# A decoder step on eight cores: joint first units, later turns and decay products, sample products in parts

## The chip, the cores and the metric

One Trainium2 chip; the program runs on all 8 cores, and each core computes the whole key side again for the tokens that come before its own block, so no core waits for another. The metric is the device time of the slowest core, in microseconds (us). The engines are named as the profile names them: PE (TensorE), PEld (its weight loads), DVE (VectorE), ACT (ScalarE), POOL (GpSimd) and SP (SyncE, which only issues DMAs here).

## What is computed

One layer of a hybrid trunk, cut to what the change touches. A core owns 128 prompt tokens (BLK) and 8 sample tokens (ST), together N = 136. For the up to 896 tokens before its own it needs only their contribution to the recurrent state.

```
h  = x * rsqrt(mean(x*x) + eps) * norm_mix            # RMSNorm, one scale per token
p  = h @ w_in                                          # 256 ka, 512 fb, 16 low rank columns matter for earlier tokens
log_alpha = log_sigmoid((lra) @ w_a2 + b_a) / 16       # group A, two tiles of 128 channels (SA = 2)
f  = lb + (1 - lb) * sigmoid(fb);  kb = 1 - f          # group B, four tiles (HB = 4)
S_t = diag(a_t) S_{t-1} + k_t v_t^T;  o_t = S_t^T q_t  # per head, prompt from zero, samples from a given state
o  = head_rmsnorm(o) * silu(g);  x = x + o @ w_o;  x = x + SwiGLU(RMSNorm(x));  y = RMSNorm(x)
```

## The kernel before, in words

Every engine has its instructions written out by hand in one stream, and semaphores join the streams; nothing is scheduled by a planner. A wait holds back everything that stands behind it on its engine. SP issues all weight and token loads in the order of the list `UNITS` into eleven slots of SBUF; a load waits until what its slot held is consumed.

**Key phase** (the first quarter of the span, the part that the change rewrites). The earlier tokens come in blocks of 256, 256, 256 and 128 tokens (`NT`), the last block together with the core's own 136 tokens (264 columns). For each block the kernel wants six key tiles of 128 channels by the block's tokens. Each fp32 product is made of three fp32r products (`three`, L1249 to L1251: high by high, high by low, low by high), over 8 row blocks, so a tile is 24 matmuls. ACT makes the high part of an operand (L588 for the token columns X, L571 for the key weights W), DVE the low part (L867, L881). The stages of one block are:

- `rows` (ACT, L633 to L604): square sums of the tokens' rows R, then the inverse root, which gives a scale per token; `diagonals` (DVE, L921) puts it on a diagonal, and `spread_scales` (PE, L1311) multiplies by ones to lay it out along the free axis; `spread_read` (ACT, L680) copies it to `rsb`.
- `gate_columns` (DVE, L983 to L965): the four group B tiles times the scale, then the low rank rows (L987), which `decay_rows` (PE, L1349, L1350) multiplies by w_a2.
- ACT: sigmoid of group B (L592 to L596) and its log (`log_f`, L704); `log_gate` (L609 to L615) for group A; DVE sums the logs along the tokens (`scans`, L1035), ACT takes their exponentials (L723, L727), DVE multiplies keys by them (L1055, L1062). `key_columns` (DVE, L995) reads the two group A tiles.
- `turn_block` (PE, L1303) transposes the finished keys of a block; `turned` on ACT (L648, L649) and DVE (L901) makes high and low parts of them, `kt_hi` and `kt_lo`.

The stages of neighbouring blocks overlap: while PE makes the tiles of block i, ACT and DVE work on block i-1. PE's order in block i is: four group B tiles, spread(i), one group A tile, low rank(i), one group A tile, turn(i-1), decay(i). For the last block the tiles go one to a bank in the order of `LAST_TILES`, with the low rank product sixth, and each bank is read by DVE (L1020, L1016). The scale of the own tokens comes from a row load of its own (`ROWS_OWN`), two squares on ACT (L623, L624), two small diagonals on DVE (L914, L915) and two small products on PE (L1314, L1315).

**Start.** PE runs 14 warming products on ones (L1336), the low rank product of the first half of the columns X0 (L1330), 8 more warming products, and then the products of block 0, row by row as DVE's low parts come. X0 and W0 are two units of 1 MB each.

**Afterwards.** Own projections Q, V (`own_unit`, L1285); eight `m_tile`s (kt times the T units) with eight pieces of the local attention between them; one of these is `o_s`, the sample tokens' outputs: part 0 multiplies the state (L1541, 8 columns) and part 1 the sample attention (L1492, 8 rows and 8 columns), eight matmuls each. Then gates, the output projection, the feed-forward layer (L1275, L1276, L1640), and the last scale (L1241) with two output DMAs from SP.

## Time and profile before

| | us |
|---|---|
| median of 3 runs (380.67 to 380.84) | 380.84 |
| the profiled execution, its own time | 380.78 |
| its span on the slowest core (6) | 379.0 |
| spans of the eight cores | 375.8 to 379.0 |
| PE busy | 370.9 (98%) |
| DVE, ACT, POOL busy | 186.5, 168.9, 53.5 |

The span runs from a core's first instruction to its last; the time of the execution lies 1.8 us above it. Positions below are microseconds from the start of the span. PEclk is the granted clock of PE as a share of 2.4 GHz: 1.00 is 2.4 GHz, 0.50 is 1.2 GHz.

### The profile page before, as it was taken

The page shows a single profiled execution, that of the slowest core. Times are in us where ns is not written, and L with a number is a line of the kernel's source. Part 1 is how long each engine was busy: PE and PEld are TensorE (multiplying, and loading weights), DVE is VectorE, ACT ScalarE, POOL GpSimd, SP SyncE. Part 2 cuts the span into 40 slices and gives each one's busy share as a digit, 9 for nine tenths or more (in the row PEclk, how much of TensorE's full clock was granted, in tenths as well). Part 3 has the DMA queues.
Part 4 walks back from the last instruction along what each step waited for, and adds up shares of the span by engine and source line. Part 5 has one row for each costly group of instructions (what it writes and reads, how often), then busy time and mean ns, then how long its engine had stood idle before and what let it go on. Part 6 is the DMA issues. An engine that isn't in the chain of part 4 may idle for free.

```text
span 379.0 us, 7020 instructions; the slowest of 8 cores (375.8 to 379.0 us)
## 1 busy us (share of the span) xinstructions
PE 370.9 (98%) x3040; PEld 351.5 (93%) x3040; DVE 186.5 (49%) x278; ACT 168.9 (45%) x258; POOL 53.5 (14%) x69
## 2 busy tenths in 40 slices
PE   8999999999999999999999999999999999999994
PEld 7899989889999988888888989999999999999994
DVE  0676777695737312124101124689787878311113
ACT  1785899884754031211200145357765666120000
POOL 0000000002109940000000030051211121110010
PEclk9999999999999999999998999999999999999998
DMA  7979634300687505323102699769999997639201
GB/s 187 317 258 259 243 107 173 105 7 0 227 271 261 202 3 210 110 104 105 57 16 97 195 310 330 316 179 331 328 332 358 343 323 260 202 112 304 85 2 59
DMA packets 12432, 72.84 MB, mean 192 GB/s; under 512 B 1520, under 2 KB 1904, under 8 KB 5360
## 3 DMA queue, kind: packets, MB, share of 16 engines
q1 hardware_dynamic: 12096, 71.53, 56.2%
q0 software_dynamic: 160, 0.79, 0.5%
q8 instruction: 24, 0.39, 0.4%
q14 instruction: 8, 0.07, 0.1%
q10 hardware_dynamic: 144, 0.07, 0.1%
HBM read 71.03 MB, written 1.34 MB: 191 GB/s over the span
## 4 chain that ended last, share of the span: by engine, by line
PE 95%; DVE 3%; issue 1%; DVEq 0%; ACT 0%; POOL 0%; POOLq 0%
PE ps L1275 16%; PE ps L1249 12%; PE ps L1250 11%; PE ps L1285 11%; PE ps L1251 11%; PE ps L1640 11%; PE ps L1276 6%; PE ps L1595 3%; PE ps L1336 3%; PE ps L1481 2%; PE ps L1485 1%; PE ps L1330 1%; PE ps L1303 1%; DVE kb L1055 1%; DVE hx L1192 1%
## 5 line engine op out<-in xcount | busy, mean ns | idle before, releaser
L1275 PE MATMUL ps<-hx,w_hi 128*128 128x272 f32 x352 | 83.8, 336 | 0.2 <-DVE hx L1192 0.2
L1276 PE MATMUL ps<-hx,w_lo 128*128 128x136 f32 x352 | 79.6, 226 | 0.0
L1276 PEld LDWEIGHTS ps<-hx,w_lo 128*128 128x128 f32 x352 | 67.2, 191 | 0.0
L1275 PEld LDWEIGHTS ps<-hx,w_hi 128*128 128x128 f32 x352 | 66.3, 188 | 0.4 <-DVE hx L1192 0.4
L1168 DVE TENSOR_TENSOR w_lo<-raw,w_hi 128x2048 fp32r<-128x2048 f32 x22 | 53.5, 2435 | 17.9 <-ACT w_hi L804 17.9
L804 ACT ACTIVATE w_hi<-raw 128x2048 fp32r<-128x2048 f32 x22 | 42.0, 1911 | 14.2 <-PE ps L1276 10.7
L1249 PE MATMUL ps<-x_hi,res_hi 128*128 128x256 f32 x144 | 41.9, 291 | 0.5 <-DVE x_lo L867 0.5
L1285 PE MATMUL ps<-hl,raw 128*128 128x136 f32 x352 | 42.0, 280 | 0.0
L1285 PEld LDWEIGHTS ps<-hl,raw 128*128 128x128 f32 x352 | 41.2, 190 | 0.2 <-issue 0.2
L1640 PE MATMUL ps<-hid,raw 128*128 128x136 f32 x352 | 41.0, 279 | 0.0
L1640 PEld LDWEIGHTS ps<-hid,raw 128*128 128x128 f32 x352 | 40.8, 190 | 0.0
L1250 PE MATMUL ps<-x_lo,res_hi 128*128 128x256 f32 x144 | 40.7, 283 | 0.0
L1251 PE MATMUL ps<-x_hi,res_lo 128*128 128x256 f32 x144 | 40.7, 283 | 0.0
L766 ACT ACTIVATE m<-ps,pv 128x768 f32<-128x768 f32 x8 | 7.2, 900 | 72.8 <-PE ps L1251 72.8
L1249 PE MATMUL ps<-kt_hi,t_hi 128*128 128x512 f32 x112 | 39.6, 353 | 0.0
L1250 PE MATMUL ps<-kt_lo,t_hi 128*128 128x512 f32 x112 | 38.5, 344 | 0.0
L1251 PE MATMUL ps<-kt_hi,t_lo 128*128 128x512 f32 x112 | 38.3, 342 | 0.0
L1249 PEld LDWEIGHTS ps<-x_hi,res_hi 128*128 128x128 f32 x144 | 27.6, 191 | 2.0 <-issue 0.8
L1250 PEld LDWEIGHTS ps<-x_lo,res_hi 128*128 128x128 f32 x144 | 27.6, 192 | 0.1
L1251 PEld LDWEIGHTS ps<-x_hi,res_lo 128*128 128x128 f32 x144 | 27.6, 192 | 0.0
L1249 PEld LDWEIGHTS ps<-kt_hi,t_hi 128*128 128x128 f32 x112 | 21.5, 192 | 3.8 <-issue 1.0
L541 POOL TENSOR_TENSOR uu<-uu,rso 128x544 f32<-128x544 f32 x11 | 15.2, 1381 | 67.4 <-DVE uu L1210 67.4
(258 smaller groups left out, 570.1 us busy)
## 6 DMA issues: line engine op xcount, KB each, us to landing
raw<-in_F SPq DMA_DIRECT2D x22, 1024.0 KB, 12.8
raw<-in_D SPq DMA_DIRECT2D x8, 1024.0 KB, 5.8
raw<-in_R SPq DMA_DIRECT2D x4, 1024.0 KB, 11.7
raw<-in_V SPq DMA_DIRECT2D x4, 1024.0 KB, 5.8
raw<-in_S SPq DMA_DIRECT2D x8, 512.0 KB, 4.3
raw<-in_G SPq DMA_DIRECT2D x4, 1024.0 KB, 6.5
raw<-in_O SPq DMA_DIRECT2D x4, 1024.0 KB, 14.2
raw<-in_T SPq DMA_DIRECT2D x8, 448.0 KB, 4.5
```

What stands on the lines that cost most here:

```text
L541: nc.gpsimd.tensor_tensor(uu[q % 2][:], uu[q % 2][:], rso[:].unsqueeze(1).broadcast_to([P, 4, N]), ALU.mult).then_inc(uu_done, 1)
L804: nc.scalar.activation(w_hi[i % 3][:], raw_of(u), ACT.Copy).then_inc(whi_act, 1)
L1168: nc.vector.tensor_tensor(w_lo[i % 3][:], raw_of(u), w_hi[i % 3][:].bitcast(F32), ALU.subtract).then_inc(wlo_done, 1)
L1249: mm(out, a_hi, b_hi, start=first, stop=False, skip_group_check=shared)
L1250: mm(out, a_hi, b_lo, start=False, stop=False, skip_group_check=shared)
L1251: return mm(out, a_lo, b_hi, start=False, stop=last, skip_group_check=shared)
L1275: mm(ps[:, bank, 0:NN], hi, h, start=first, stop=False)
L1276: return mm(ps[:, bank, 0:N], lo, h[:, 0:N], start=False, stop=last)
L1285: last = mm(tile_ps(name, t), w[:, k, P * t:P * (t + 1)], acts[:, k, :], start=k == 0, stop=k == KD - 1)
L1336: mm(ps[:, 7, 0:256], ones_t, ones[:], start=True, stop=True)
L1595: last = mm(tile_ps(f"O{p}", t), w[:, k, P * t:P * (t + 1)], og[:, k, :], start=k == 0 and t == 0, stop=k == KD - 1, skip_group_check=True)
L1640: last = mm(ps[:, LAST_BANKS[t], 0:N] if p == 3 else tile_ps(name, t), w[:, k, P * t:P * (t + 1)], hid[:, f, :], start=f == 0 and (t == 0 ...
```

## The change

- **Joint units.** X0 and W0 become A0 and A1: each holds one half of the first columns and the matching half of the first key weights. ACT and DVE split them in steps of two column rows and one weight row (`first_parts`). PE makes 12 warming products instead of 22, then for each half the low rank product and the rows of the first two tiles. W2 is loaded ahead of the constants, X1 ahead of R0. The first two row pairs of block 0 go to banks 4 and 5.
- **Own square sums.** The `ROWS_OWN` load and its squares, diagonals and small products are gone; POOL squares `xo` and adds up the rows (a multiply of 1088 elements, then adds of 544, 272 and 136), one PE product spreads the sum, and ACT takes the inverse root.
- **Order in the key phase.** `rows(i+1)`, the split of block i+2 and `spread_read(i+1)` move on ACT ahead of `log_gate(i)`; on DVE `diagonals`, the low split and `gate_columns(i+1)` move ahead of group A's scans. Spread products get bank 6 and the scale two buffers. On PE, spread(0) moves into block 1, turn(0) and decay(1) two tiles into block 2, turn(1) behind the first of the last tiles, decay(2) behind the third.
- **Own phase.** V0 goes ahead of turn(3), and DVE reads turn(3) behind the own scan.
- **Sample products in parts.** `o_s` part 1 is cut into two parts of four heads; part 0 and the first of them stand in the seventh `m_tile` (rows 3 and 6), the other in the eighth.
- **End.** The last scale and the output go in three parts (4, 2 and 2 row blocks), the middle one by ACT's DMA queue.

```diff
-UNITS = [("X", 0, KD * NT[0]), ("W", 0, 2048), ("W", 1, 2048), ("W", 2, 2048), ("R", 0, 2048), ("X", 1, KD * NT[1]),
-         ("R", 1, 2048), ("X", 2, KD * NT[2]), ("R", ROWS_OWN, 2048), ("X", 3, KD * NT[3]), ("R", 2, 2048)]
+UNITS = [("A", 0, 2048), ("A", 1, 2048), ("W", 1, 2048), ("W", 2, 2048), ("X", 1, KD * NT[1]), ("R", 0, 2048), ("R", 1, 2048),
+         ("X", 2, KD * NT[2]), ("X", 3, KD * NT[3]), ("R", 2, 2048)]
...
+            pool.wait_ge(ka_done, 1)
+            own(nc.gpsimd.tensor_tensor(own_sq[:], xo[:], xo[:], ALU.mult))
+            for n in (4, 2):
+                settle()
+                own(nc.gpsimd.tensor_tensor(own_sq[:, 0:n], own_sq[:, 0:n], own_sq[:, n:2 * n], ALU.add))
+            settle()
+            nc.gpsimd.tensor_tensor(sso[:], own_sq[:, 0], own_sq[:, 1], ALU.add).then_inc(own_sum, 1)
...
+            def first_parts(half):
+
+                act.wait_ge(*landed(U["A", half]))
+                x, w = first_views(half)
+                for k in (0, 2):
+                    c = slice(4 * half + k, 4 * half + k + 2)
+                    nc.scalar.activation(x_parts(0)[0][:, c], x[:, k:k + 2], ACT.Copy).then_inc(first_hi, 1)
+                    key_weight(0, 4 * half + k, w[:, k]).then_inc(first_hi, 1)
+                    key_weight(0, 4 * half + k + 1, w[:, k + 1]).then_inc(first_hi, 1)
...
             next_columns(1)
+            rows(0)
             spread_read(0)
-            rows(1)
...
                 log_f(bx[:, SA:, 1:n + 1], u[:, :, 0:n], lnf_act)
+                if i + 1 < NB:
+                    rows(i + 1)
                 if i:
                     turned(i - 1)
+                if i + 2 < NB:
+                    next_columns(i + 2)
+                if i + 1 < NB:
+                    spread_read(i + 1)
...
                 nc.scalar.activation(u[:, :, 0:n], bx[:, SA:, 0:n], ACT.Exp).then_inc(eb_act, 1)
-                if i + 1 < NB:
-                    spread_read(i + 1)
...
-                if i + 2 < NB:
-                    next_columns(i + 2)
-                    if i == 0:
-                        rows(ROWS_OWN)
-                    rows(i + 2)
...
                 dve.wait_ge(lnf_act, i + 1)
                 scans(range(SA, SLOTS), bx[:, :, 1:n + 1], scanb_done)
+                if i + 1 < NB - 1:
+                    diagonals(i + 1)
                 if i:
                     turned(i - 1)
+                if i + 2 < NB:
+                    next_columns(i + 2)
+                if i + 1 < NB - 1:
+                    gate_columns(i + 1)
...
                 for s in range(HB):
+                    if s == 0 and i == 2:
+                        pe.wait_ge(u_done, i)
+                    if s == 1 and i == 1:
+                        spread_scales(0)
+                    if s == 2 and i == 2:
+                        turn_block(0)
+                        decay_rows(1)
+                    if s == 3 and i == 1:
                         decay_rows(0)
...
             for c, (to, bank) in enumerate(LAST_TILES):
+                if c == 1:
+                    turn_block(NB - 3)
                 if c == 2:
                     spread_scales(NB - 1)
+                if c == 3:
+                    decay_rows(NB - 2)
...
-            m_tile(KD - 2, {4: lambda: piece("o_s", 0)})
+            m_tile(KD - 2, {3: lambda: piece("o_s", 0), 6: lambda: piece("o_s", 1)})
             s_step(KD - 3)
-            m_tile(KD - 1, {2: lambda: piece("o_s", 1), 5: lambda: piece("state_s")})
+            m_tile(KD - 1, {2: lambda: piece("o_s", 2), 5: lambda: piece("state_s")})
```

On DVE there is one line more: for the third block (i = 2) `diagonals(NB - 1)` stands ahead of the group B scans.

How the orders move, at two places. **ACT, behind the read of block 0's scale** (`rsb`; `hl` holds block 0's group B values, `raw,ssum` are the squares of R1, `za` is group A's gate). Before:

```order
L680 ACTIVATE rsb<-ps 128x256
L633 ACTIVATE raw,ssum<-raw 128x1024 x2
L599 ACTIVATE rst<-ssum,eps 128x2
L604 ACTIVATE rst<-rst 128x2
L592 ACTIVATE hl<-hl 128x1024
L594 ACTIVATE hl<-hl,ones 128x1024
L596 ACTIVATE hl<-hl 128x1024
L704 ACTIVATE bx<-hl,lbw 128x256 x4
L609 ACTIVATE za<-ps,pv 128x256 x2
```

Now:

```order
L703 ACTIVATE rsb<-ps 128x256
L625 ACTIVATE hl<-hl 128x1024
L627 ACTIVATE hl<-hl,ones 128x1024
L629 ACTIVATE hl<-hl 128x1024
L730 ACTIVATE bx<-hl,lbw 128x256 x4
L658 ACTIVATE raw,ssum<-raw 128x1024 x2
L632 ACTIVATE rst<-ssum,eps 128x2
L637 ACTIVATE rst<-rst 128x2
L621 ACTIVATE x_hi<-raw 128x1024 x2
L703 ACTIVATE rsb<-ps 128x256
L642 ACTIVATE za<-ps,pv 128x256 x2
```

The squares of R1 moved from ahead of the sigmoid to behind it and its logs, and X2's split and the next scale's read moved ahead of group A's gate.

**DVE, from group B's factors of block 0** (`kb<-hl,lbw`; `dg` is the diagonal, `ub<-ps,rsb` the next block's group B tiles, `ub<-za` group A's gate). Before, `dg` for block 1 stood ahead of this piece:

```order
L921 TENSOR_SCALAR dg<-con,rst 128x128 x2
L1025 TENSOR_SCALAR kb<-hl,lbw 128x256 x4
L1035 SCALAR_TENSOR_TENSOR bx<-ones,bx 128x256 x4
L1047 SCALAR_TENSOR_TENSOR ub<-za 128x2x256
L1035 SCALAR_TENSOR_TENSOR bx<-ones,bx,ub 128x256 x2
L983 TENSOR_TENSOR ub<-ps,rsb 128x4x256
```

Now:

```order
L1062 TENSOR_SCALAR kb<-hl,lbw 128x256 x4
L1074 SCALAR_TENSOR_TENSOR bx<-ones,bx 128x256 x4
L962 TENSOR_SCALAR dg<-con,rst 128x128 x2
L915 TENSOR_TENSOR x_lo<-raw,x_hi 128x1024 x2
L1022 TENSOR_TENSOR ub<-ps,rsb 128x4x256
L1026 TENSOR_TENSOR ls<-ps,rsb 128x256
L1000 CAST ls_hi<-ls 128x256
L1004 SCALAR_TENSOR_TENSOR ls_two<-ls_hi,con,ls 128x256
L1092 SCALAR_TENSOR_TENSOR ub<-za 128x2x256
L1074 SCALAR_TENSOR_TENSOR bx<-ones,bx,ub 128x256 x2
```

The diagonal moved behind group B's scans, and the next block's columns and low rank rows moved ahead of group A's scans.

## Rows read from the trace of the kernel before

**Rows 1.** All cores: span and mean granted clock.

```profile
core 2: 377.0 us, clock 1.000
...
core 6: 379.0 us, clock 0.991
```

**Rows 2.** PE timeline, core 6, the stalls: start us, us, line, [idle before].

```profile
52.74 1.53 PE L1303 MATMUL ps<-con,kb 128*128 128x128 f32 x12 [0.30 <-DVE kb L1062]
...
55.22 0.39 PE L1249 MATMUL ps<-x_hi,res_hi 128*128 128x256 f32 x1 [0.47 <-DVE x_lo L867]
```

**Rows 3.** Window of core 6, 200 to 205 us; PEclk is the third column from the end.

```profile
200.00:205.00 5.00, 5.00 (x23) 4.27 (x23) 0.23 (x1) 0.00 (x0) 0.00 (x0) 0.68 0.25 105
```

**Rows 4.** PE timeline, core 6, the sample attention product.

```profile
198.73 1.95 PE L1492 MATMUL ps<-att_s,v_s 8*128 8x8 f32 x16
```

**Rows 5.** PE timeline, core 6, the start.

```profile
10.36 0.64 PE L1330 MATMUL ps<-raw,lr 128*32 128x256 f32 x8
10.93 3.72 PE L1336 MATMUL ps<-ones 128*128 128x256 f32 x16
14.30 0.47 PE L1249 MATMUL ps<-x_hi,res_hi 128*128 128x256 f32 x1
...
29.64 0.59 PE L1311 MATMUL ps<-dg,ones 128*128 128x256 f32 x2
```

**Rows 6.** PE timeline, core 6, later places of the key phase.

```profile
66.84 0.59 PE L1311 MATMUL ps<-dg,ones 128*128 128x256 f32 x2
...
97.00 1.47 PE L1303 MATMUL ps<-con,kb 128*128 128x128 f32 x12
```

**Rows 7.** ACT timeline, core 6, the start.

```profile
8.93 1.06 ACT L588 ACTIVATE x_hi<-raw 128x1024 fp32r<-128x1024 f32 x1 [6.47 <-DMA raw<-in_X]
12.59 1.70 ACT L571 ACTIVATE res_hi<-raw,pv 128x256 fp32r<-128x256 f32 x4 [2.60 <-DMA raw<-in_W]
...
20.36 3.30 ACT L571 ACTIVATE res_hi<-raw,pv 128x256 fp32r<-128x256 f32 x8
24.68 1.06 ACT L633 ACTIVATE raw<-raw 128x1024 f32<-128x1024 f32 x1 [1.03 <-DMA raw<-in_R]
```

**Rows 8.** DVE timeline, core 6, durations of the key phase.

```profile
27.47 0.48 DVE L921 TENSOR_SCALAR dg<-con,rst 128x128 f32<-128x128 f32 x2 [2.71 <-ACT rst L604]
...
60.10 2.68 DVE L1035 TENSOR_TENSOR_SCAN bx<-ones,bx 128x256 f32<-128x256 f32 x4 [0.80 <-ACT bx L704]
...
71.37 0.42 DVE L987 TENSOR_TENSOR ls<-ps,rsb 128x256 f32<-128x256 f32 x1 [2.19 <-PE ps L1330]
...
72.56 1.22 DVE L1055 TENSOR_TENSOR kb<-kb,ub 128x1024 f32<-128x1024 f32 x1
...
81.83 2.16 DVE L901 SCALAR_TENSOR_TENSOR kt_lo<-ps,rst,kt_hi 128x512 fp32r<-128x512 f32 x4
...
88.08 1.11 DVE L1020 TENSOR_TENSOR ub<-ps,rsc 128x264 f32<-128x264 f32 x3
```

**Rows 9.** ACT timeline, core 6, one block's chain.

```profile
54.56 1.04 ACT L592 ACTIVATE ub<-ub 128x1024 f32<-128x1024 f32 x1
...
57.92 2.08 ACT L704 ACTIVATE bx<-ub,lbw 128x256 f32<-128x256 f32 x4
59.90 0.67 ACT L648 ACTIVATE kt_hi<-ps,rst 128x512 fp32r<-128x512 f32 x1
...
61.75 0.83 ACT L609 ACTIVATE za<-ps,pv 128x256 f32<-128x256 f32 x2
...
64.57 1.04 ACT L723 ACTIVATE ub<-bx 128x1024 f32<-128x1024 f32 x1
```

**Rows 10.** POOL timeline, core 6, a multiply of 1088 elements.

```profile
88.13 2.00 POOL L459 TENSOR_TENSOR hl<-xo,pv 128x1088 f32<-128x1088 f32 x1 [86.66 <-DVE kb L1062]
```

**Rows 11.** Timeline of POOL and DVE together, core 6.

```profile
122.51 1.34 POOL L486 TENSOR_TENSOR qo<-qo,e 128x544 f32<-128x544 f32 x1
...
122.66 3.94 DVE L873 TENSOR_TENSOR t_lo<-raw,t_hi 128x448 fp32r<-128x448 f32 x2
```

More of the change, by code:

```diff
@@ L405, in load @@
                     sp.wait_ge(pe_c, len(LAST_TILES))
-                if 5 <= SLOT[kind, i] < ROWS_SLOT and not slot_uses(u):
+                if 5 <= SLOT[kind, i] < 10 and kind in "OFD" and not [q for q in slot_uses(u) if UNITS[q][0] in "OFD"]:
                     sp.wait_ge(pe_m, KD)
@@ L426, in _ @@
                 load(u)
-            for half in range(2):
-                c = slice(4 * half, 4 * half + 4)
-                sp.wait_ge(y_done, half + 1)
-                sp.dma_start(y_out[:, c], osq[:, c]).then_inc(y_out_ld, 16)
-            sp.wait_ge(y_out_ld, 32)
+            for part in (0, 2):
+                a, b = Y_PARTS[part]
+                sp.wait_ge(y_done, part + 1)
+                sp.dma_start(y_out[:, a:b], osq[:, a:b]).then_inc(y_out_ld, 16)
+            sp.wait_ge(y_out_ld, 16 * len(Y_PARTS))
             sp.wait_ge(st_out_ld, 16)
@@ L653, in _ @@
             act.wait_ge(pv_ld, 16)
-            for half in range(2):
-                split_x_hi(0, [half])
-                split_hi(U["W", 0], [half])
+            first_parts(0)
+            first_parts(1)
             act.wait_ge(set_done, 1)
@@ L937, in _ @@
                                     ALU.mult).then_inc(lr_done, 1)
-            for half in range(2):
-                split_lo(U["X", 0], [half])
-                split_lo(U["W", 0], [half])
+            first_parts(0)
+            first_parts(1)
             split_lo(U["W", 1])
+            split_lo(U["W", 2])
             dve.wait_ge(con_ld, 32)
@@ L1325, in key_tile, with low_rank_half @@
                 return last
-            def low_rank_half(out, x, half):
+            def low_rank_half(out, rows, half):
                 for j in range(4):
-                    last = mm(out[32 * j:32 * j + 32], lr[:, 4 * half + j, :], x[:, 4 * half + j, :], start=half == 0, stop=half == 1)
+                    last = mm(out[32 * j:32 * j + 32], lr[:, 4 * half + j, :], rows[:, j, :], start=half == 0, stop=half == 1)
                 return last
@@ L1343, in low_rank @@
                 for half in range(2):
-                    last = low_rank_half(ps[:, 3, 0:n], by_k(U["X", i], KD), half)
+                    last = low_rank_half(ps[:, 3, 0:n], by_k(U["X", i], KD)[:, 4 * half:4 * half + 4], half)
                 last.then_inc(pe_l, 1)
@@ new lines, in _ @@
+            pe.wait_ge(ones_set, 1)
+            warm(12)
+            pe.wait_ge(lr_done, 1)
+            for half in range(2):
+                pe.wait_ge(*landed(U["A", half]))
+                last = low_rank_half(ps[:, 3, 0:NT[0]], first_views(half)[0], half)
+                if half:
+                    last.then_inc(pe_l, 1)
+                for k in range(KD // 2):
+                    pe.wait_ge(first_lo, FIRST_STEPS * half + FIRST_ROW[k])
+                    for s in range(2):
+                        key_tile(0, 0, s, ps[:, gate_bank(0), 256 * s:256 * (s + 1)], [4 * half + k], s == 0, True)
@@ new lines, in _ @@
+            for half in range(2):
+                for k in range(KD // 2 * half, KD // 2 * (half + 1)):
+                    if k % (KD // 2) < KD // 2 - 1:
+                        pe.wait_ge(key_lo, half * (KD // 2 - 1) + k % (KD // 2) + 1)
+                    else:
+                        pe.wait_ge(lo_done, split_count(U["W", 1], half))
+                    for s in range(2):
+                        last = key_tile(0, 1, s, ps[:, gate_bank(0) + 1, 256 * s:256 * (s + 1)], [k], s == 0, True)
@@ new lines, in _ @@
+            last.then_inc(pe_b, 1)
+            pe.wait_ge(lo_done, split_count(U["W", 2]))
+            for s in range(SA):
+                last = key_tile(0, 2, s, ps[:, 2, 256 * s:256 * (s + 1)])
+            last.then_inc(pe_a, 1)
+            for i, n in list(enumerate(NT))[1:-1]:
+                pe.wait_ge(lo_done, split_count(U["X", i]))
+                for s in range(HB):
+                    if s == 0 and i == 2:
[6 more added lines that the diff above has]
+                    if s == 3 and i == 1:
@@ L1429, in _ @@
                         for half in range(2):
-                            last = low_rank_half(ps[:, bank, cols], x, half)
+                            last = low_rank_half(ps[:, bank, cols], x[:, 4 * half:4 * half + 4], half)
                 else:
@@ L1489, in piece @@
             def piece(name, part=None):
-                if part == 1:
-                    for h in range(NH):
+                if part:
+                    for h in range(NH // 2 * (part - 1), NH // 2 * part):
                         last = mm(ps[:, 7, ST * h:ST * (h + 1)], v_s[:, h, :], att_s[:, h, :],
                                   start=False, stop=True, skip_group_check=True)
-                    last.then_inc(pe_piece, 1)
+                    if part == 2:
+                        last.then_inc(pe_piece, 1)
                     return
```

208 lines of the change are left out of this document (95 added, 113 removed).

## The prediction

> **What bounds the kernel now.** The cores first. Core 6 ends last, at 379.0 us, with a mean granted clock of 0.991; core 2, one of those at 1.000, needs 377.0 [rows 1]. Then the page: PE is busy for 370.9 of 379.0 us, so time is won in three ways alone: less work on PE, fewer waits of PE, a higher clock. The PE timeline shows where it waits in the key phase: 0.30 us ahead of turn(0), 0.47 us ahead of block 2's tiles [rows 2], and 0.31 and 0.66 us at the same two places a block later (I leave those rows out, and the pattern is the same). That is 1.74 us; with the emptying and filling of the array at these four places (about 0.16 us each by the overlap of neighbouring records) 2.4 us. The windows show where the clock falls: between 200 and 205 us core 6 was granted 0.68 of 2.4 GHz [rows 3], so about 3.2 of 5 us stood at 1.2 GHz. What PE did just before was the sample attention product, 16 passes with 8 rows and 8 columns in 1.95 us [rows 4], in which most of the array does nothing. Core 2 does the same and keeps its clock.
>
> **Price of the fall.** (1 - 0.68) x 5 = 1.6 us of full clock are missing [rows 3], an upper bound, and the ends of cores 6 and 2 lie 2.0 us apart [rows 1], of which a part is core 6's later loads. I take 1.5 us.
>
> **The start.** Before, the first real product starts at 14.30 us, behind 8 warming products in 3.72 us [rows 5]. Now PE ends 12 warming products at about 10.36 - 2 x 0.46 = 9.45 us and the low rank product (0.57 us to the next start) at 10.0. A0 lands where X0 did, at 8.93 us [rows 7]. ACT needs about 0.6 us for two column rows (half of 1.06, and a start), and DVE 0.7 for their low parts and 0.45 for a weight row, so the first product starts at about 10.7 us; PE stands for 0.65 us. A row of two tiles is 6 matmuls, 0.73 us on PE, and ACT and DVE need (0.6 + 2 x 0.41)/2 = 0.71 us for one: they keep up. A1 lands as W0 did, at 12.59 us [rows 7]; its rows begin at 14.35, 0.2 us late, and W1's at 17.3. W2's split of 3.3 us, begun at 20.36 us before [rows 7], can start about 0.7 us earlier (the constants no longer go ahead of it, and the copy of w_a2 stands behind it), and is whole at 23.5, about 0.4 us after PE asks for it. Block 0's three row pairs (each 48 matmuls, 5.81 us at the pitch of (66.84 - 55.22)/96 = 0.121 us [rows 2, 6]) end at 29.4 us. Before, spread(0) started at 29.64 with one tile still to come [rows 5], so block 1 began at 29.64 + 0.35 + 2.9 = 32.9. **Gain: 3.5 us**, of which the 0.45 us of spread(0) comes back inside block 1. X1 takes R0's place in the queue (24.68 us [rows 7]) and needs 3.4 us of splits, so it is ready at 28.1, ahead of 29.4. R0 comes a unit later, about 27.8; with 2.79 us of squares and root and 0.48 of diagonal (24.68 to 27.47 [rows 7, 8]) that is 31.1 against spread(0) at 32.3. Both are hidden; without that cover of 1.2 us each would show one for one.
>
> **Without any wait** the rest up to turn(2) is 64.1 - 2.4 us as before (32.9 to 97.00 [rows 6]), plus spread(0), less 0.2 us for two own products in place of three: turn(2) would start at about 91.7 and not 97.00, 5.3 us earlier.
>
> **New waits.** I followed the order of each engine from spread(0), which starts at 32.3 us.
>
> 1. *Spread(1).* The read of the scale ends 1.0 us behind the start of spread(0), the group B columns on DVE 1.25 later. Then ACT: sigmoid 57.92 - 54.56 = 3.36 us, logs 59.90 - 57.92 = 1.98 [rows 9], and now behind them the squares of R1, 2.79 us, and the diagonal, 0.5 us [rows 8]. Sum 10.95 us. PE reaches spread(1) after 0.45 + 3 x 2.9 + 0.55 (decay(0)) = 9.75. PE stands for 1.2 us. Before, the squares of R1 stood ahead of the sigmoid.
> 2. *Spread(3)* waits likewise on the squares of R3, behind block 2's logs. From the end of low rank(2): low rank rows 72.56 - 71.37 = 1.2 us [rows 8], group A's scans 2.1, its exponential 0.55, sigmoid and logs 5.35, squares of one tile 1.7, diagonal 0.3: 11.2 us. PE has a tile, a last tile, turn(1) and another: 3 x 2.97 + 1.25 = 10.2. Wait: 1.1 us.
> 3. *Tile 3* writes the bank that turn(1) used, so it needs DVE's low parts of turn(1). They stand behind the group B scans, which stood behind the diagonal of (2): 2.6 + 2.16 [rows 8] = 4.75 us, against 0.55 + 3.1 + 0.55 on PE. Wait: 0.55 us.
> 4. *The last low rank product* needs the first of the last tiles read. Decay(2) comes now only ahead of tile 3; gate 64.57 - 61.75 = 2.82 us [rows 9], and from there scans, multiplies and the first read (83.99 to 88.08 [rows 8]) 4.1 us, and 0.4: 7.4 us against two tiles, 5.95, and 0.5 for the wait of (3). Wait: 1.2 us.
>
> Sum 4.1 us. Each is a difference of two long chains; half a microsecond of error in each is possible, so 2 to 6 us.
>
> **GpSimd.** Its four operations start when the first group A keys are read and take 2.00 [rows 10], 1.34 [rows 11] and, scaled down, 0.8 and 0.5 us. The bounds for what they do to DVE: nothing, as for the reads of the last tiles beside POOL's multiply (three in 1.11 us [rows 8, 10]), and 2.7 us, as for two low parts of 448 elements which took 3.94 us beside POOL's multiplies [rows 11] and 1.2 elsewhere. The group B scans of block 0 fall on the third and fourth operation and have two operands in SBUF, as the low parts do; I take 0.8 us, all of it ahead of the diagonal for spread(1). The Trainium skill (GPSIMD Engine Reference, Specifications) says that GpSimd's SBUF interface is shared with VectorE and contended by instructions with two SBUF inputs. By that rule the scans pay; the trace agrees for the low parts (3.94 us).
>
> **Sample products.** Cut in two, each thin stretch is about 1 us with products between. No PE work is added. If it works, 1.5 us on core 6. **V0 ahead of turn(3)** and the later read are hidden: PE does V1 (3.7 us) meanwhile, and DVE needs about 2. **The three-part output**: 0, between -0.3 and +0.3, an estimate.
>
> **Sum.** 379.0 - 5.3 + 4.1 + 0.8 - 1.5 = 377.1 us of span. The profiled execution took 380.78 us, 1.8 over its span, and the median of the runs is 380.84, the same. So 378.9 us; a little off for the output, **378.8 us**, 0.5% faster. A measurement of this kernel can tell about 0.2% (0.8 us) from no change.
>
> **Rivals.**
> - *The waits are smaller* (POOL does not hold DVE, the chains overlap better than I count): 2 to 3 us less, 375 to 377 us. For it: turns and products were moved by just one or two tiles, and all four waits come out at 1.2 us or less. Against: the squares do stand behind sigmoid and logs.
> - *The clock still falls at the sample products* on some core, or the change's first stand of PE does it elsewhere: 378.8 + 1.5 = 380.3 us, no change. For it: three of the eight cores fall there now (0, 3 and 6) and five, with the same products, do not, so little decides it; the state products behind (8 rows too) stay whole.
> - *Slower: the clock falls in the key phase.* Place: PE's waits at spread(1) (1.2 + 0.8 us) and spread(3), and the wait for A0 on a core where it lands late. Before, no stand there was over 0.7 us and the clock stayed at 1.00; at the kernel's end, where PE stops, the clock falls. Each fall costs 1.5 to 1.7 us, on the chain of PE; two of them and the old fall kept give 378.8 + 3.2 + 1.5 = 383.5, two alone 382.0. It decides if a stand clearly longer than those 0.7 us is more than the clock bears. The Trainium skill (TensorE: Matmul & The Clock Gate, HAM oscillation — how this bites in real kernels) says that waits between groups of matmuls bring PE back to the half clock again and again; by that rule it is 382.0.
> - *The cut does nothing, and the start gains nothing since the loads decide*: 381 us.
>
> **How the numbers follow.** My forecast 0.42 (377.8 to 379.6), smaller waits 0.18, one fall kept or new 0.20 (380.1 to 381), slower 0.16, nothing 0.04. Faster by over 0.2% (under 380.1): 0.62. Within 0.2%: 0.18. Slower: 0.20. Range, leaving one in ten at each end: 376.3 to 381.8.
>
> **What would show it.** First real product at about 10.7 us and block 1 at about 29.4; PE waiting 1 to 2 us on DVE's `dg` ahead of spread(1) and spread(3), and on `kt_lo` and the first read of the last tiles; turn(2) at 96 to 97 us; DVE's first four scans longer than 2.68 us; clock 1.00 from 195 to 210 us on all cores. Wrong: turn(2) before 94 us, or a PEclk under 1.00 before 110 us.

## The result and the profile after

| | before | after |
|---|---|---|
| median of 16 runs each, same chip, us | 380.94 | 382.0 |
| ratio of the times, with 95% interval | | 1.0023 [1.0013, 1.0033] |
| profiled execution: own time, us | 380.78 | 382.18 |
| its span on the slowest core, us | 379.0 (core 6) | 380.4 (core 5) |
| block 1's first product, eight cores, us | 31.3 to 32.9 | 28.2 to 30.6 |
| own columns' first product (Q0), eight cores, us | 97.1 to 98.7 | 98.4 to 101.3 |
| from there to the end, slowest core, us | 280.3 | 279.1 |

The kernel is slower by 0.23%. The forecast was 0.5% faster, with a range that ends 0.2 us under the measured median. Ratios here and below compare fast executions alone, since in some executions the cores of a die run at a lower granted clock (one of 16 of the changed kernel, seven of twelve of late_squares_2). Per core, first to last instruction (compare [rows 1]):

```profile
core 0: 378.3 us, clock 0.992
core 1: 377.7 us, clock 0.996
core 2: 379.1 us, clock 0.995
...
core 5: 380.4 us, clock 0.990
```

In the profiled execution before, two cores were at 1.000; in this one none is. Windows of core 5 (engines' busy time, then PEclk, DMA share and GB/s; the one at 200 us compares with [rows 3]):

```profile
10.00:15.00 5.00, 4.06 (x21) 4.06 (x22) 4.60 (x10) 4.47 (x11) 0.00 (x0) 0.66 0.97 320
...
45.00:50.00 5.00, 4.27 (x22) 4.09 (x23) 4.08 (x6) 3.74 (x7) 0.00 (x0) 0.66 0.86 318
...
200.00:205.00 5.00, 5.00 (x34) 4.21 (x31) 0.23 (x1) 0.00 (x0) 0.00 (x0) 1.00 0.60 213
```

The fall at 200 us is gone, on all eight cores (none is under 0.94 from 195 to 210 us). In its place core 5 has two: one at the start and one behind 45 us. The second is on six of the eight cores (0.66 to 0.73 in this window, on core 4 0.86, and 0.80 in the window ahead; cores 1 and 3 have none), the first on core 5 alone. What PE waited for on core 5 (us in total, times, longest; answers to [rows 2]):

```profile
PE ps L1354 <- DVE dg L962: 2.6, 1, 2.6
PE ps L1358 <- DVE dg L962: 1.2, 1, 1.2
PE ps L1289 <- DVE res_lo L889: 1.1, 1, 1.1
PE ps L1379 <- POOL ones L460: 1.1, 1, 1.1
PE ps L1373 <- DMA raw<-in_A: 1.0, 1, 1.0
PE ps L1373 <- DVE ub L1057: 1.0, 1, 1.0
PE ps L1289 <- DVE kt_lo L947: 0.7, 1, 0.7
```

A stand is a stretch in which PE waits. The four stands of the key phase are the four that the prediction named: `dg` ahead of spread(1) and spread(3), `kt_lo` ahead of tile 3, the first last tile's read (`ub`, L1057) ahead of the low rank. Three are within 0.25 us of the forecast. The first is 2.6 us on all eight cores. The PE timeline at it (start, length, engine, line, operation, tiles, [idle before <- releaser]):

```profile
42.86 0.28 PE L1291 MATMUL ps<-x_hi,res_lo 128*128 128x256 f32 x1
45.73 1.22 PE L1354 MATMUL ps<-dg,ones 128*128 128x256 f32 x2 [2.59 <-DVE dg L962]
...
46.96 0.41 PE L1290 MATMUL ps<-x_lo,res_hi 128*128 128x256 f32 x1
47.18 0.41 PE L1291 MATMUL ps<-x_hi,res_lo 128*128 128x256 f32 x1
```

Products that took 0.28 us ahead of the stand take 0.41 behind it. Why `dg` comes late is in the VectorE and the GpSimd timeline of the same core:

```profile
39.20 3.51 DVE L1062 TENSOR_SCALAR kb<-hl,lbw 128x256 f32<-128x256 f32 x4 [1.64 <-ACT hl L629]
42.63 2.67 DVE L1074 TENSOR_TENSOR_SCAN bx<-ones,bx 128x256 f32<-128x256 f32 x4
45.22 0.46 DVE L962 TENSOR_SCALAR dg<-con,rst 128x128 f32<-128x128 f32 x2
```

```profile
37.71 2.00 POOL L471 TENSOR_TENSOR own_sq<-xo 128x1088 f32<-128x1088 f32 x1 [36.24 <-DVE kb L1034]
39.79 2.22 POOL L474 TENSOR_TENSOR own_sq<-own_sq 128x544 f32<-128x544 f32 x2
42.09 0.48 POOL L476 TENSOR_TENSOR sso<-own_sq 128x136 f32<-128x136 f32 x1
```

The four group B products of block 0 (`kb`) take 3.51 us; the same four take 1.38 to 1.39 in blocks 1 and 2. GpSimd's square sums lie exactly beside them. The scans behind are not longer (2.67): they start at 42.63, 0.06 us after the last square sum has ended, though ScalarE's logs end at 41.2.

What the fall costs can be read from cores with and without it. From spread(1) to spread(3), with the same waits between them, core 1 (no fall) takes 36.63 us and core 5, whose spread(1) starts at 45.73, 38.07. Core 1's two, then core 5's second:

```profile
44.20 0.70 PE L1354 MATMUL ps<-dg,ones 128*128 128x256 f32 x2 [2.58 <-DVE dg L962]
80.83 0.49 PE L1358 MATMUL ps<-dg,ones 128*128 128x128 f32 x2 [1.22 <-DVE dg L962]
```

```profile
83.80 0.49 PE L1358 MATMUL ps<-dg,ones 128*128 128x128 f32 x2 [1.24 <-DVE dg L962]
```

Cores 1 and 3 take 36.6 us, the six with a fall 38.1 to 38.2. So this fall costs 1.4 to 1.5 us.

### The profile page after: what moved, and what is told of

Its sections match the earlier page's. It is cut to its first block, busy times and chain, and to the rows that moved or that the text cites. A ratio compares the mean times of both kernels' runs of the same rounds, so it can differ in the third digit from the quotient of the medians.

```text
span 380.4 us, 6975 instructions; the slowest of 8 cores (377.7 to 380.4 us)
## 1 busy us (share of the span) xinstructions
PE 366.4 (96%) x3018; PEld 348.2 (92%) x3018; DVE 186.9 (49%) x279; ACT 167.4 (44%) x256; POOL 57.4 (15%) x73
## 3 DMA queue, kind: packets, MB, share of 16 engines
HBM read 69.98 MB, written 1.34 MB: 188 GB/s over the span
## 4 chain that ended last, share of the span: by engine, by line
PE 87%; DVE 5%; ACT 3%; DMA 2%; issue 1%; DVEq 0%; SPq 0%; ACTq 0%
PE ps L1315 16%; PE ps L1325 11%; PE ps L1689 11%; PE ps L1289 10%; PE ps L1290 9%; PE ps L1291 9%; PE ps L1316 6%; PE ps L1644 3%; DMA raw<-in_A 2%; PE ps L1529 2%; PE ps L1533 1%; DVE bx L1074 1%; PE ps L1373 1%; DVE kb L1062 1%; PE ps L1343 1%
## 5 line engine op out<-in xcount | busy, mean ns | idle before, releaser
L829 ACT ACTIVATE w_hi<-raw 128x2048 fp32r<-128x2048 f32 x22 | 42.0, 1911 | 14.4 <-PE ps L1316 10.7
L1289 PE MATMUL ps<-x_hi,res_hi 128*128 128x256 f32 x144 | 43.1, 299 | 1.1 <-DVE res_lo L889 1.1
L1291 PE MATMUL ps<-x_hi,res_lo 128*128 128x256 f32 x144 | 41.9, 291 | 0.0
L1290 PE MATMUL ps<-x_lo,res_hi 128*128 128x256 f32 x144 | 41.8, 290 | 0.0
L1325 PEld LDWEIGHTS ps<-hl,raw 128*128 128x128 f32 x352 | 41.2, 190 | 0.2 <-issue 0.2
L1289 PEld LDWEIGHTS ps<-x_hi,res_hi 128*128 128x128 f32 x144 | 28.9, 201 | 3.0 <-DVE res_lo L889 2.0
L1290 PEld LDWEIGHTS ps<-x_lo,res_hi 128*128 128x128 f32 x144 | 28.8, 200 | 0.1
L1291 PEld LDWEIGHTS ps<-x_hi,res_lo 128*128 128x128 f32 x144 | 28.7, 199 | 0.0
```

The costliest lines, as they stand in the source:

```text
L829: nc.scalar.activation(w_hi[i % 3][:], raw_of(u), ACT.Copy).then_inc(whi_act, 1)
L1289: mm(out, a_hi, b_hi, start=first, stop=False, skip_group_check=shared)
L1290: mm(out, a_hi, b_lo, start=False, stop=False, skip_group_check=shared)
L1291: return mm(out, a_lo, b_hi, start=False, stop=last, skip_group_check=shared)
L1325: last = mm(tile_ps(name, t), w[:, k, P * t:P * (t + 1)], acts[:, k, :], start=k == 0, stop=k == KD - 1)
```

## The experiments

Four theories. **A**: GpSimd's square sums hold the `kb` products, which makes the stand ahead of spread(1) more than 1 us longer, and the long stand makes the clock fall. **B**: the squares of the rows behind sigmoid and logs set the stand, GpSimd or not. **C**: the start, with fewer warming products and a first unit that lands late on some cores, makes the clock fall there. **D**: the cut of the sample products is worth a fall. The runs came in four groups, each with its own runs of the kernel before; ratios are to these.

| kernel | group | ratio to the kernel before |
|---|---|---|
| the change, again | 2 | 1.0048 [1.0030, 1.0066] |
| squares at block 1 (late_squares) | 1 | 0.9997 [0.9983, 1.0011] |
| the same | 2 | 0.9983 [0.9967, 0.9999] |
| stand filled (filled_stand) | 1 | 1.0030 [1.0015, 1.0044] |
| the same | 2 | 0.9998 [0.9984, 1.0011] |
| rows 1 first (rows1_first) | 1 | 0.9941 [0.9928, 0.9953] |
| the same | 3 | 0.9911 [0.9894, 0.9927] |
| rows 1 and 3 first, squares late (all_moved) | 2 | 0.9976 [0.9957, 0.9994] |
| rows 1 and 3 first (rows13_early) | 3 | 0.9867 [0.9847, 0.9888] |
| the same, start filled (rows13_warm15) | 4 | 0.9857 [0.9830, 0.9884] |
| the same as rows13_early, sample products whole | 4 | 0.9889 [0.9860, 0.9919] |
| start filled alone (start_filled) | 3 | 1.0009 [0.9996, 1.0021] |
| start filled, low part moved (best_try) | 3 | 1.0011 [1.0000, 1.0023] |
| cut alone on the kernel before | 1 | 0.9979 [0.9969, 0.9988] |
| the same | 4 | 0.9975 [0.9956, 0.9994] |

The change itself came out at 1.0023 in the first measurement and at 1.0048 in group 2, above the 1.0013 to 1.0033 expected there, so a difference of two ratios across groups means little under about 0.3%. Group 1 needs a word more. There the kernel before took 393.2 us, and in all four traces the granted clock stood at 0.81 in long stretches, as here in the kernel with the cut alone, core 5:

```profile
110.00:115.00 5.00, 5.00 (x39) 5.00 (x38) 1.66 (x4) 2.37 (x4) 0.00 (x1) 0.81 0.81 287
...
235.00:240.00 5.00, 5.00 (x38) 5.00 (x38) 4.71 (x9) 2.97 (x4) 0.00 (x0) 0.81 0.96 341
```

0.81 is neither level of the other groups, and PE is busy without a gap in these windows, so nothing of the kernel's own waits made it. The Trainium skill (TensorE: Matmul & The Clock Gate, Seeing it yourself) tells of a limiter that takes a die to 13/16 of the clock when three of its cores run dense matmuls; the 0.81 agrees, the whole die does not: the cores came in pairs, and in the trace of the filled stand cores 6 and 7 had 0.81 from 60 to 70 us while the other two of their die were not under 0.95. Why only one group had it no run here shows; it wasn't the chip, as groups 1 and 2 ran on the same one. I rest nothing on group 1 that another group doesn't repeat.

### The square sums later

```
-            pool.wait_ge(ka_done, 1)
+            pool.wait_ge(u_done, 2)
             own(nc.gpsimd.tensor_tensor(own_sq[:], xo[:], xo[:], ALU.mult))
```

> The changed kernel with one wait moved: GpSimd's square sums of the own columns start once u_done has reached 2 (block 1's gate columns, 49.1 us in the changed kernel's trace) and not at ka_done 1 (37.6 us). Theory A (GpSimd holds VectorE): the four kb products at 39.20 us, 3.51 us beside the squares, go back to about 1.39 us, as they take at 59.02 us. The scans behind them then start when ScalarE's logs are done (41.2 us) instead of at 42.63, dg(1) is made at about 43.9 us (its roots end at 43.93), and the stand ahead of the spread of block 1 falls from 2.59 to 1.2 us. If the clock falls there because of the length of that stand, it no longer falls between 45 and 50 us, and the time is 1.4 us of stand and 1 to 1.5 us of clock better: ratio to the kernel before 0.995 to 0.997. Theory B (the squares of the rows behind the sigmoid set the stand): the products on VectorE get shorter, the stand stays within 0.3 us of 2.59, and the ratio stays at 1.002. In both, other VectorE instructions at 49 to 54 us may be longer in their place.

> The kernel with GpSimd's squares at u_done 2 once more, now beside the changed kernel on the same chip. Theory A (the squares lengthen the kb products, 1.4 us of the stand): the stand is 1.2 to 1.3 us as in its first trace, and the time is 0.3 to 0.8% under that of the changed kernel (1.4 us of stand, and 1 to 1.5 us of clock if the changed kernel's clock falls there). If the difference is only 0.2 to 0.4%, the clock gave nothing and the stand alone counts.

> The changed kernel itself, unaltered, as the anchor for the kernels that stand beside it on the same chip: the runs of the first group had a granted clock of 0.81 in long stretches that neither earlier trace had, so that ratios to the kernel before may not carry over from one chip to another. If ratios do carry over, this one is at 1.0013 to 1.0033 again, with a stand of 2.6 us ahead of the spread of block 1 and the four kb products at 3.5 us.

In group 1, 0.9997 was a miss against the 0.995 to 0.997 expected. Beside each other in group 2: the change 1.0048, with the later squares 0.9983 (from five executions), so 0.65% less, or 0.4 to 0.9% by the two intervals. VectorE of core 2 (late_squares_2):

```profile
37.38 1.38 DVE L1062 TENSOR_SCALAR kb<-hl,lbw 128x256 f32<-128x256 f32 x4 [1.62 <-ACT hl L629]
39.56 2.68 DVE L1074 TENSOR_TENSOR_SCAN bx<-ones,bx 128x256 f32<-128x256 f32 x4 [0.80 <-ACT bx L730]
...
47.76 1.11 DVE L1000 CAST ls_hi<-ls 128x256 fp32r<-128x256 f32 x1
48.91 1.54 DVE L1004 SCALAR_TENSOR_TENSOR ls_two<-ls_hi,con,ls 128x256 fp32r<-128x256 f32 x1
50.37 1.26 DVE L1092 SCALAR_TENSOR_TENSOR ub<-za 128x512 f32<-128x512 f32 x1
51.66 1.49 DVE L1074 TENSOR_TENSOR_SCAN bx<-ones,bx,ub 128x256 f32<-128x256 f32 x2
```

The `kb` products are at 1.38 us, and the stand ahead of spread(1) at 1.34 to 1.37 us on all eight cores (1.18 to 1.35 in group 1): near the 1.2 that the prediction had worked out without GpSimd, and 1.25 us shorter than with its squares beside the products. No core falls at 45 us. The hold has moved with its cause: beside the squares at 46.72 to 51.97 us the cast takes 1.11 and not 0.29, `ls_two` 1.54 and not 0.48, the minimum and subtraction 1.26 and not 0.68. That is 2.5 us; beside the products it was 2.1. So about 2 to 2.5 us of hold come with these four operations wherever they lie, and the place decides what they cost. The Trainium skill (SBUF — State Buffer, Who interferes with whom) says that copies, casts and products with a scalar can take a mode that uses the port pair shared with GpSimd, and that whoever comes second then waits for the whole instruction; the trace agrees for the cast (0.29 to 1.11) and the products. A holds for the stand. B is refuted for the extra 1.25 us, and right for the 1.2 to 1.4 that stay.

### The stand filled, and nothing earlier

```
                 last.then_inc(pe_b, 1)
+                if i == 1:
+                    warm(5)
                 spread_scales(i)
```

> The changed kernel with five warming products (128x256, f32, 0.4 us each at full clock) put on TensorE ahead of the spread of block 1, where it stands 2.59 us. No wait goes, so dg(1) is as late as before and the spread starts at 45.7 to 45.9 us; only the stand is filled. Theory A (a stand of 2.6 us makes the clock fall, which costs 1 to 1.5 us more than the stand itself): the granted clock of 45 to 50 us is 0.95 or more on all cores, where six of eight showed 0.66 to 0.86, and the ratio to the kernel before is 0.997 to 1.000 instead of 1.0023. Theory B (the clock falls for another reason, such as the start): the clock of 45 to 50 us stays at 0.7 and the ratio stays at 1.002.

> Five warming products in the stand ahead of the spread of block 1 once more, now beside the changed kernel. If the stand's length is what makes the clock fall at 45 us, this kernel shows no fall there and is 1 to 1.5 us (0.25 to 0.4%) faster than the changed kernel on the same chip, though no wait is shorter. If the two are within 0.15%, the fall's cost is not to be had back by filling, or the fall does not come on this chip.

This tells the stand from the clock. In group 2 the spread starts as late as before (45.75 us on core 1), PE has worked on waste until 0.42 us ahead of it, and the window behind is at full clock on all eight cores. Core 1:

```profile
40.00:45.00 5.00, 5.00 (x37) 4.72 (x35) 5.00 (x7) 4.94 (x11) 2.43 (x3) 1.00 0.01 2
45.00:50.00 5.00, 4.58 (x44) 3.73 (x42) 4.11 (x6) 4.26 (x8) 0.00 (x0) 1.00 0.91 313
```

0.9998 against 1.0048: 0.5%, 1.9 us (0.3 to 0.7% by the two intervals), from a kernel that does more work and waits for the same; the fall alone, by the traces above, is 1.4 to 1.5 us. In group 1 it was 1.0030, a miss: the fall at 45 us was gone there too, but cores 6 and 7 had 0.81 from 55 to 70 us where the neighbours in that group had 1.00. That one stays open.

### The squares of the rows ahead

```
             spread_read(0)
+            rows(1)
             for i, n in enumerate(NT):
...
-                if i + 1 < NB:
+                if 0 < i < NB - 1:
                     rows(i + 1)
```

and `diagonals(1)` behind `key_columns(0)` on VectorE. In rows13_early besides: `rows(3)` behind block 1's first exponential on ScalarE, where it stood idle for 3.1 us, and `diagonals(3)` behind `key_columns(2)`.

> The changed kernel with the squares of block 1's rows put back ahead of the sigmoid of block 0 on ScalarE and dg(1) put back behind block 0's key columns on VectorE, as in the kernel before; GpSimd's squares stay where they are. Theory A and theory B alike: dg(1) is there by about 38.5 us, the stand ahead of the spread of block 1 goes from 2.59 to 0, the clock of 45 to 50 us is 0.95 or more, and the time falls by 2.6 us of stand and 1 to 1.5 us of clock, less what the later gate chain of block 0 (sigmoid 1.4 us later) brings out at the next waits: ratio 0.991 to 0.996. If the saved time turns up in a stand ahead of turn(0), decay_rows(1) or the later spreads instead (third theory: VectorE's chain of block 0 is the bound of this stretch anyway), the ratio is 0.999 to 1.002. The four kb products stay longer than 2 us if GpSimd's squares still lie beside them.

> The kernel with the squares of block 1's rows ahead of the sigmoid of block 0 once more, on whatever chip this group gets. Its first ratio, 0.9941, came from a chip with long stretches at 0.81 of the clock. If the gain is the stand of 2.6 us and the clock behind it, it is at 0.990 to 0.996 here too, with no stand ahead of the spread of block 1, and stands of 1.2, 0.7 and 1.0 us in blocks 2 and 3. If it is given back at the hx wait at 245 to 250 us, where weights that come late hold VectorE (2.0 us on one core of the kernel with both squares moved), it is 0.996 to 0.999, and the cores with a stand of over 1 us there show a fall of the clock.

> As the former, and the squares of block 3's rows also earlier, in ScalarE's idle time, with dg(3) behind block 2's key columns; GpSimd's squares stay at ka_done 1. Beside the kernel with everything moved this tells what the later GpSimd squares cost: there they lay on the casts and sums at 48 to 52 us (0.29, 0.48 and 0.68 us became 1.11, 1.54 and 1.25), and TensorE stood 1.35 us ahead of turn(0). Expected here: no stand over 0.5 us ahead of turn(0), the stand of 1.2 us ahead of the spread of block 3 gone, 0.4 and 1.25 us at the last tiles, so about 1 us less than the former, ratio lower than its by 0.001 to 0.003, unless the hx wait takes it back.

0.9941 and 0.9911 with one set moved, 0.9867 with both, 0.4% below its neighbour where 0.1 to 0.3% was expected. PE's waits in rows13_early, core 6, which ends at 372.0 us at a clock of 0.999:

```profile
PE ps L1377 <- DVE ub L1061: 1.2, 1, 1.2
PE ps L1383 <- POOL ones L460: 1.1, 1, 1.1
PE ps L1293 <- DVE kt_lo L950: 0.4, 1, 0.4
PE ps L1293 <- DVE res_lo L892: 0.3, 1, 0.3
```

Both stands on `dg` are gone, and the later sigmoid shows in no stand. GpSimd still holds the `kb` products (2.78 us in this trace), and it costs nothing, since no `dg` stands behind them.

### Everything moved

```
-            pool.wait_ge(ka_done, 1)
+            pool.wait_ge(u_done, 2)
```

on top of rows13_early.

> The changed kernel with GpSimd's squares at u_done 2, the squares of block 1's rows ahead of the sigmoid of block 0, and those of block 3's rows in ScalarE's idle time ahead of the exponent that waits for the scans of block 1's sample (3.1 us idle at 72.7 us in the changed kernel), with dg(3) behind block 2's key columns. Theory A: the stands of 2.6 and 1.2 us ahead of the spreads of blocks 1 and 3 are gone, those of 0.7 (kt_lo) and 1.0 (last low rank) stay or grow by up to 0.7 us together, so 3.1 to 3.8 us and the clock's 1 to 1.5 us come off: 376 to 377 us on a chip where the kernel before takes 381, ratio 0.987 to 0.992. Rival (VectorE's chain is the bound there and hands the waits to later places): ratio 0.995 or more, with stands of over 1 us ahead of the turns or the decay products.

0.9976, a miss. Two things went wrong. The later squares now hold VectorE where there is no slack: 1.3 us ahead of turn(0) (`kb` below) and 1.2 ahead of spread(2) (`kt_lo`), which rows13_early has not. And two cores lose more at 248 us. Core 2, waits and windows:

```profile
PE ps L1319 <- DVE hx L1237: 2.0, 1, 2.0
PE ps L1347 <- DVE kb L1107: 1.3, 1, 1.3
PE ps L1377 <- DVE ub L1061: 1.2, 1, 1.2
PE ps L1358 <- DVE kt_lo L950: 1.2, 1, 1.2
```

```profile
245.00:250.00 5.00, 2.99 (x23) 2.66 (x23) 4.50 (x10) 2.02 (x6) 3.10 (x5) 0.99 0.49 164
250.00:255.00 5.00, 5.00 (x31) 5.00 (x31) 4.89 (x6) 2.51 (x3) 2.81 (x5) 0.67 1.02 256
```

On this core the first F unit is split at 235.39 us, 5.52 us after ScalarE was ready for it; on core 4 at 229.43. The second unit's low part then lies on VectorE ahead of the residual, PE stands for 2.0 us on `hx`, and the clock falls. On core 5 it is 1.7 us with a fall too; these two end at 381.0 and 380.8, the other six at 375.5 to 378.4. In the trace of before this stand was 0.2 to 0.3 us on every core. It goes with how late the unit lands for its core: ScalarE's wait for it was at most 3.84 us before; waits of 4.2, 4.5 and 4.7 us in rows13_early go with stands of 0.6, 1.0 and 1.2 us, and here 4.6, 5.2 and 5.5 us with 1.1, 1.7 and 2.0. Winning time ahead of a load that lands no earlier would do that, but it is not the whole of it: the kernel before with the cut alone has one core with 4.6 us of wait and 1.0 us of stand (cut_alone_2), and its key phase is unchanged.

### The low part of the second F unit later, and the start filled

```
-            warm(12)
+            warm(15)
...
-            weight_lo(1)
             def residual(p):
...
+            weight_lo(1)
             weight_lo(2)
```

on top of rows13_early.

> As the former, with 15 warming products in place of 12 and with VectorE's low part of the second F unit behind the four hx steps and not ahead of them. The late first unit costs cores that get it late 0.5 to 1.2 us ahead of the low rank and 1.1 us ahead of the first products, and the clock fell to 0.66 at 10 to 15 us on 2 of 8 cores in the changed kernel's second trace; three more warming products (0.43 us each) fill it. The hx wait is then 0.2 to 0.3 us on all cores. If both hold, the slowest core is within 1 us of the median core and the ratio is 0.984 to 0.990. If weights that come late stand on TensorE in another place (a wait for the next F units), the ratio is the former's.

1.0011, a miss. My way out made its own stand, on all eight cores, and the clock fell on all eight. Core 2:

```profile
PE ps L1319 <- DVE w_lo L1213: 3.9, 1, 3.9
```

```profile
245.00:250.00 5.00, 1.07 (x9) 0.91 (x8) 5.00 (x6) 2.47 (x3) 2.68 (x5) 0.83 1.01 275
250.00:255.00 5.00, 5.00 (x24) 5.00 (x25) 1.87 (x1) 0.00 (x0) 0.00 (x0) 0.50 0.96 285
```

PE needs that low part sooner than I had read: its first product on `hx` is at 243.22 us, and from 245.79 it stands until 249.72, since VectorE starts on the low part behind the last `hx` step, at 247.39. The start, filled by the same kernel, was tried alone:

> The changed kernel with 15 warming products in place of 12, nothing else. Theory C (the start, with fewer warming products and a late first unit, costs a fall of the clock at 10 to 15 us on the slowest core, 1 to 1.5 us): no fall there on any core, and the ratio to the kernel before is 0.998 to 1.001. Theory A alone (the fall at 45 us decides the slowest core, with or without the start's): 1.002 to 1.005 as the changed kernel.

1.0009, under the 1.0023 and 1.0048 of the change, though its interval meets that of the first. No core falls at 10 to 15 us, seven of eight still fall at 45. And on top of rows13_early, without the moved low part:

> The same kernel, with the cut, and 15 warming products in place of 12. In its trace two of eight cores fell to 0.66 at 10 to 15 us, and their spans were 374.8 and 375.5 us against 372.0 to 372.6 of the cores without any fall. If the start's fall is what is left of the slowest core, no core falls there, spans lie at 372 to 374 us, and the ratio is 0.983 to 0.986. If the first unit comes no earlier and the fall had no part in the slowest core's end, 0.986 to 0.989.

0.9857, 376.9 us, the lowest time here, though its interval covers rows13_early's ratio, so that a gain in time is not shown. The clock differs plainly in the traces, and no core falls at the start. Window 10 to 15 us, core 0, of rows13_early and then of rows13_warm15:

```profile
10.00:15.00 5.00, 3.88 (x22) 3.85 (x20) 4.80 (x10) 4.67 (x11) 0.00 (x0) 0.66 1.03 339
```

```profile
10.00:15.00 5.00, 5.00 (x45) 3.69 (x44) 4.31 (x10) 4.18 (x10) 0.00 (x0) 1.00 1.00 331
```

### The sample products

On the kernel before, and the other way round on rows13_early:

```
-            m_tile(KD - 2, {4: lambda: piece("o_s", 0)})
+            m_tile(KD - 2, {3: lambda: piece("o_s", 0), 6: lambda: piece("o_s", 1)})
             s_step(KD - 3)
-            m_tile(KD - 1, {2: lambda: piece("o_s", 1), 5: lambda: piece("state_s")})
+            m_tile(KD - 1, {2: lambda: piece("o_s", 2), 5: lambda: piece("state_s")})
```

> The kernel before with one part of the change alone: the eight sample products between the key product's tiles are issued as two groups of four, at two places, instead of all eight in one. Same work. Theory A (as predicted): the fall of the granted clock at 200 to 205 us (0.66 to 0.68 on three of eight cores) is gone, and the slowest core is 1.0 to 1.5 us faster, ratio 0.996 to 0.998. Theory B (the cut does nothing or the slowest core is set elsewhere): ratio 0.999 to 1.001.

> The kernel before with the sample products issued as two groups of four, once more: the first time it ran on a chip with long stretches at 0.81 of the clock. If the cut takes away the fall at 200 to 205 us, no core shows 0.7 there, and the ratio is 0.996 to 0.998. If only three of eight cores fell there and the slowest core is as often another, it is 0.998 to 1.000.

> The kernel with the squares of the rows of blocks 1 and 3 moved ahead (GpSimd's squares early), and the eight sample products issued in one piece again, as in the kernel before; same work. If the cut is worth a fall of the clock on the slowest core, some cores show 0.66 to 0.70 at about 193 to 200 us, and the time is 1.0 to 1.5 us above that of the same kernel with the cut, ratio 0.989 to 0.991 instead of 0.987. If the cut is worth nothing, 0.986 to 0.988.

0.9979 and 0.9975 alone, and in neither trace is a core under 0.94 at 195 to 210 us. With the products whole again, cores 1 to 4 fall, as core 1 shows, and core 5 with the same products does not:

```profile
195.00:200.00 5.00, 5.00 (x23) 4.36 (x23) 0.22 (x1) 0.00 (x0) 0.00 (x0) 0.68 0.17 66
```

0.9889 against 0.9867 with the cut (0.9857 in its own group, but with the start filled too), in the direction expected, with intervals that overlap. That the cut takes the fall away is shown from both sides. What it is worth the traces tell better than the ratios. From the first own product (Q0) to the end, the three cores of before with the fall take 280.2 to 280.3 us and the five without 278.7 to 278.8: the fall costs 1.5 us, as predicted. With the cut alone (cut_alone_2) seven cores take 279.0 to 279.1 us, so the cut itself costs each core some 0.3 us, and 1.2 us stay as its gain on a core that fell. On the kernel before, that made 0.2 to 0.25% (0.8 to 0.95 us).

## Why the prediction was wrong

**The step that failed first is the clock in the key phase, which the sum puts at nothing.** The prediction forecast a stand of 1.2 + 0.8 = 2.0 us at spread(1) and kept the fall of the clock there as a rival with 16% ("slower: the clock falls in the key phase"), with place, mechanism and price. That rival is what came: a fall behind spread(1) on six of eight cores, 1.4 us on core 5, and one at the start on core 5, 1.3 us more. Its point of decision, "clearly longer than those 0.7 us", was half right. Single stands of 1.2 to 1.4 us, of which there is at least one in every changed kernel here, never made the clock fall. Nor did one of 1.5 and one of 1.6 at `hx`. 1.7 and 2.0 did once each, 2.6 in 20 of 24 cases (the change twice, start_filled), 3.9 in eight of eight. By these rows the forecast's own 2.0 us would more likely have cost a fall than not. At the start it was two stands in a row: where the unit cost 0.7 us or more ahead of the 1.1 us for the first products, 17 of 19 cores fell; where it cost 0.6 or less, none did.

**The second step is the GpSimd term**, "the group B scans of block 0 fall on the third and fourth operation ... I take 0.8 us". The bounds, 0 and 2.7 us, held; the hold is 2.1. But it fell on the four `kb` products, one operation of VectorE earlier, and the scans began just after GpSimd had ended. The products must be through before the scans may start, so 1.25 of the 2.1 us came out at `dg` (the 0.8 us for which VectorE otherwise waits for the logs covered the rest). Measured is 2.59 us: 1.35 without GpSimd (1.2 forecast) and 1.25 with it (0.8 forecast). It is this excess that took the stand from a length that never cost a fall to one that mostly did. I had passed over the products, because they read one tensor and the scans two. The row of the Trainium skill that the prediction cites (GPSIMD Engine Reference, Specifications) names VectorE instructions in a two-port mode beside those with two SBUF inputs; the prediction used the second half alone. And the trace of before had a product with a scalar beside a GpSimd product, on every core. Core 6:

```profile
113.93 1.37 POOL L470 TENSOR_TENSOR qo<-qo,sg 128x544 f32<-128x544 f32 x1 [15.68 <-DVE qa L893]
114.14 1.32 DVE L1079 TENSOR_SCALAR la<-la 128x272 f32<-128x272 f32 x1
```

1.32 us for 272 elements, where four products of 256 elements take 1.38 to 1.39 together with nothing beside them. The prediction passed over that row.

**Term by term, core 5**, turn(2) forecast at 96.6 us (91.7 + 4.1 + 0.8) and measured at 99.63, 3.0 us later:
- *Start*: block 1 was to begin at 29.4 and began at 30.6. The first product was at 10.94 against 10.7. From it to spread(0) core 5 took 22.5 us (to 33.45) and core 1, with the same 1.1 us stand and no fall, 21.2 (10.69 to 31.92), so the fall cost 1.3 us; 0.3 us came back elsewhere. On the other seven cores block 1 began at 28.2 to 29.5, as forecast or better. The slowest core of before and that of after are not the same: what a core gets depends on when A0 lands, and the sum had taken the landing of one core.
- *Four new waits and GpSimd*: forecast 4.1 + 0.8 = 4.9, measured 2.59 + 1.24 + 0.67 + 0.96 = 5.46 us, 0.6 more, all of it at spread(1). The fourth was right by a slip: 7.4 less 5.95 and 0.5 is 0.95 us, the prediction wrote 1.2, and 0.96 was measured.
- *Clock at spread(1)*: not in the sum, 1.4 us.
- These three give 3.2 us, 0.2 more than was found.
- *Sample products*: forecast 1.5. From Q0's first product to the end the slowest cores took 280.3 us before and 279.1 after, so 1.2: the fall was worth 1.5, and the cut costs 0.3, which the prediction put at nothing.
- *Rest without waits, output, V0*: nothing in these numbers speaks against them; they were not measured one by one.

Against a forecast of 377.1 us of span, 380.4: 3.0 us at turn(2) and 0.3 from the sample products. Without GpSimd's hold the change still stands at 0.9983 and not at the forecast 0.9947. Its slowest cores in that trace are one with the fall at the start (379.1 us) and three with 1.0 to 1.5 us of stand at `hx` (378.1 to 378.8), a wait that the prediction didn't have.

## What to carry to other kernels

Work on an idle engine isn't free if it shares a path with a busy one: put it beside instructions whose engine has slack afterwards, and look at the chain behind them, not at the ones that you think can be held. Look in the trace that you have for the instruction that you call free, beside that engine. A longer wait can cost more than itself, since the clock may go with it: here a stand of 2.6 us in place of 1.35 cost 2.5 us (0.65%), not 1.25. If such a wait can't be removed, fill it: five useless products gave about 0.5% of the time back.

## What was not expected of the hardware

Four GpSimd instructions (4.7 us in sum) held VectorE by 2.1 to 2.5 us in both places, and the ones held were a product with two scalars (0.41 us each alone, up to 1.52 beside them), a cast (0.29 to 1.11) and two instructions of multiply or minimum and subtract (0.48 to 1.54, 0.68 to 1.26). Of scans these runs say little: the one that met the squares did so for 0.3 us and was 0.1 longer. Two stands of about 1 us with 0.64 us of low rank products between mostly brought the clock to the half level, where a single one of 1.2 to 1.6 us never did. And the granted clock has a third value, 0.81, in one of four groups of runs, on the same chip as another group that had none; the kernel before took 393.2 us there and 382.1 in the others, and the ratio of the filled stand came out on the other side of 1.
